# Softmax sums divided out after the values, and layer 0's experts through one ring of split chunks

**Profile.** One profiled execution on the slowest core, in us unless ns is written; L12 is line 12 of the kernel. 1 busy time (PEld: TensorE's weight loads), 2 busy tenths in 40 slices (PEclk: granted clock), 3 DMA queues, 4 the chain that ended last, 5 costly groups with the idle time before them and its releaser, 6 DMA issues. The chain is left out here.

```text
span 1550.5 us, 15031 instructions
## 1 busy us (share of the span) xinstructions
PE 1217.0 (78%) x5695; PEld 761.0 (49%) x5695; DVE 600.9 (39%) x1156; ACT 424.7 (27%) x828; POOL 226.3 (15%) x243
## 2 busy tenths in 40 slices
PE   3399788859998749999999961978798737868771
PEld 0285344448877635555555531845477612323330
DVE  0426654333335452433334326376555430100002
ACT  1233433333223202323323313434444300100001
POOL 1111646300000000100000002127400000000001
PEclk7599999969999859999999995898899759998995
DMA  9422586732331208999999973230144339999992
GB/s 338 151 89 109 224 305 267 283 145 99 109 109 55 109 27 306 376 370 346 348 353 341 346 268 137 96 109 1 55 163 163 136 145 423 428 425 429 427 404 96
DMA packets 59444, 353.08 MB, mean 228 GB/s; under 512 B 4896, under 2 KB 6960, under 8 KB 39920
## 3 DMA queue, kind: packets, MB, share of 16 engines
q1 hardware_dynamic: 46032, 300.39, 50.4%
q0 software_dynamic: 13056, 50.74, 8.6%
q10 hardware_dynamic: 288, 1.05, 0.2%
HBM read 335.28 MB, written 16.88 MB: 227 GB/s over the span
## 5 line engine op out<-in xcount | busy, mean ns | idle before, releaser
L914 PE MATMUL bank<-rounded 128*128 128x512 f32 (+2 forms) x560 | 214.6, 383 | 36.0 <-DVE rounded L1609 32.3
L905 PE MATMUL bank<-wslot,arena 128*128 128x512 f32 x512 | 225.7, 599 | 6.4 <-DVE arena L1926 6.0
L915 PE MATMUL bank<-rounded 128*128 128x512 f32 (+2 forms) x560 | 213.1, 381 | 0.0
L916 PE MATMUL bank<-rounded 128*128 128x512 f32 (+2 forms) x560 | 212.7, 380 | 0.0
L1609 DVE TENSOR_TENSOR rounded<-wslot,rounded 128x512 fp32r<-128x512 f32 (+1 forms) x176 | 114.5, 658 | 203.4 <-ACT rounded L1305 203.4
L1230 PE MATMUL bank<-wslot,arena 128*64 128x512 f32 x480 | 157.4, 654 | 30.9 <-DMA wslot<-in_w_expert_up 13.2
L1305 ACT CAST rounded<-wslot 128x512 fp32r<-128x512 f32 (+1 forms) x176 | 103.8, 595 | 243.7 <-PE bank L916 220.6
L905 PEld LDWEIGHTS bank<-wslot,arena 128*128 128x128 f32 x512 | 96.5, 191 | 125.6 <-issue 122.5
L914 PEld LDWEIGHTS bank<-rounded 128*128 128x128 f32 x560 | 108.4, 194 | 58.5 <-POOLq L309 16.4
L1230 PE MATMUL bank<-arena 128*64 128x512 f32 x288 | 109.5, 651 | 20.4 <-DMA arena<-in_w_expert_down 5.5
L916 PEld LDWEIGHTS bank<-rounded 128*128 128x128 f32 x560 | 108.0, 193 | 20.0
(11 more groups left out here) (217 smaller groups left out, 1505.2 us busy)
## 6 DMA issues: line engine op xcount, KB each, us to landing
wslot<-in_w_expert_gate SPq DMA_DIRECT2D x27, 2048.0 KB, 9.5
wslot<-in_w_expert_up SPq DMA_DIRECT2D x26, 2048.0 KB, 9.9
wslot<-in_w_mod SPq DMA_DIRECT2D x24, 2048.0 KB, 8.1
wslot<-in_w_expert_down SPq DMA_DIRECT2D x24, 2048.0 KB, 14.9
wslot<-in_w_in SPq DMA_DIRECT2D x12, 2048.0 KB, 8.0
arena<-in_w_expert_down SPq DMA_DIRECT2D x7, 2048.0 KB, 17.7
arena<-in_w_expert_up SPq DMA_DIRECT2D x6, 2048.0 KB, 14.0
y_rows<-arena POOLq DMA_DIRECT2D x22, 512.0 KB, 10.2
```

Source lines behind the costliest of these rows:

```text
L905: ins = pe.matmul(dst, lhs(k), rhs(k), start=first and k == 0, stop=last and k == n - 1)
L914: pe.matmul(dst, hi(k, i), w_hi[:, 0:n], start=k == 0, stop=False)
L915: pe.matmul(dst, lo(k, i), w_hi[:, 0:n], start=False, stop=False)
L916: ins = pe.matmul(dst, hi(k, i), w_lo[:, 0:n], start=False, stop=k == kn - 1)
```

**Timings so far.**

| | before |
|---|---|
| median of 3 runs | 1554.76 us (1548.99 to 1555.91) |
| profiled execution | 1552.01 us, span 1550.5 us |
| PE busy | 1217.0 us (78%) |
| PE weight load busy | 761.0 us (49%) |
| DVE busy | 600.9 us (39%) |
| ACT busy | 424.7 us (27%) |
| POOL busy | 226.3 us (15%) |
| DMA | 353.08 MB, mean 228 GB/s |
| granted TensorE clock | 0.887 |

**Task.**

```python
def softmax_with_sink(logits, sink):
    m = jnp.maximum(jnp.max(logits, axis=-1, keepdims=True), sink)
    e = jnp.exp(logits - m)
    return e / (jnp.sum(e, axis=-1, keepdims=True) + jnp.exp(sink - m))
...
p = jax.nn.softmax(mla_scores(qn_b, qr_b, kn_all, kr_all), axis=-1)   # the other branch
return jnp.einsum('bhqk,bkhd->bqhd', p, v_all)
...
def expert(acc, xs):
    wg, wu, wd, g = xs
    y = (jax.nn.silu(h @ wg) * (h @ wu)) @ wd     # h: tokens x 1024, wg, wu: 1024 x 512, wd: 512 x 1024
    return acc + g[:, None].astype(h.dtype) * y, None
```

**Patch.** In attention GpSimd no longer touches the exponents: they are turned as they are, and ScalarE copies both turned heads. GpSimd instead writes, for each head, the identity scaled by the reciprocals (a diagonal); per group of four pairs TensorE multiplies ones by the eight diagonals, which spreads the reciprocals over 64 rows of each head, and VectorE copies that and multiplies the group's result by it on its way to z.

In layer 0's experts gate and up become products of split operands too. The twelve chunks of an expert (four each of gate, up, and the down of the expert before) pass one ring of four buffers: ScalarE high, VectorE low, six matmuls of TensorE. The gathered rows are split as well. A slot is refilled once VectorE has split its fourth chunk. ScalarE reads out all of y, a turn later; stores come a turn later; the next rows are turned ahead of down; the rest of the routing arithmetic (`route_rest`) moves from the head of VectorE's loop to its end.

```diff
+        xgT_hi, xgT_lo = (carve_rounded(o, 1024).rearrange("p (k t) -> p k t", k=KD) for o in (5120, 0))
+        w_ring = [(carve_rounded(8704 + 2048 * j, D), carve_rounded(9728 + 2048 * j, D)) for j in range(QUARTERS)]
...
 # attention, TensorE
-                    for odd in range(2):
-                        pe.wait_ge(*S.at("pn", 2 * v + odd + 1))
-                        if v:
-                            pe.wait_ge(*S.at(("pta", "ptd")[odd], v))
+                    if v:
+                        pe.wait_ge(*S.at("pte", 2 * v))
+                    for n, odd in enumerate(turn_heads(v)):
+                        pe.wait_ge(*S.at("ex", 2 * v + max(n, odd) + 1))
...
+                def spread(g):
...
+                    for h in range(HEADS):
+                        pe.wait_ge(*S.at("dg", HEADS * g + h + 1))
+                        ins = pe.matmul(bank[4][h % 2 * HD:(h % 2 + 1) * HD, h // 2 * P:(h // 2 + 1) * P], ones_f,
+                                        diagonal[:, h, :], start=True, stop=True)
+                    ins.then_inc(S["sp"], 1)
 # attention, VectorE
-                    dve.tensor_copy(pT[v % 2][:, 1, 0:nk, :], bank[5][:, 0:nk * P].rearrange("p (c t) -> p c t", c=nk)
-                                    ).then_inc(S["ptd"], 1)
+                def divide(g):
...
+                    dve.tensor_copy(share_t, bank[4][:, :]).then_inc(S["spe"], 1)
...
+                    dve.tensor_tensor(z[:, i, o:o + BLK], bank[6][:, :], share_t, ALU.mult).then_inc(S["yev"], 1)
 # attention, GpSimd
-                        p = prob[v % 3][:, odd, 0:nk * P]
-                        pool.tensor_scalar(p, p, share_of(v)[:, odd:odd + 1], None, ALU.mult).then_inc(S["pn"], 1)
+                        pool.tensor_scalar(diagonal[:, 2 * c + odd, :], ident, share_of(v)[:, odd:odd + 1], None, ALU.mult
+                                           ).then_inc(S["dg"], 1)
 # experts of layer 0, TensorE
-                    product(bank[2][:, :], lambda k: xgT[:, k, :], lambda k: wg[:, k, :], KD).then_inc(w_used[0], 1)
-                    product(bank[3][:, :], lambda k: xgT[:, k, :], lambda k: wu[:, k, :], KD).then_inc(w_used[1], 1)
+                    for j in range(2):
+                        for q in range(QUARTERS):
+                            pe.wait_ge(*S.at("dl", step_of(e, j) + q + 1))
+                            hi, lo = w_ring[q]
+                            for k in (2 * q, 2 * q + 1):
+                                cs = slice(k % 2 * BLK, (k % 2 + 1) * BLK)
+                                pe.matmul(bank[2 + j][:, :], xgT_hi[:, k, :], hi[:, cs], start=k == 0, stop=False)
+                                pe.matmul(bank[2 + j][:, :], xgT_lo[:, k, :], hi[:, cs], start=False, stop=False)
+                                ins = pe.matmul(bank[2 + j][:, :], xgT_hi[:, k, :], lo[:, cs], start=False,
+                                                stop=k == KD - 1)
+                            ins.then_inc(S["du"], 1)
...
                     gate_up(e)
+                    turn_rows(e + 1)
                     down(e - 1)
-                    turn_rows(e + 1)
                     turn_act(e)
 # experts of layer 0, ScalarE
+                def turn(e, last=False):
+                    high(e, 0, range(3))
+                    if not isinstance(e, int) or e > 1:
+                        read_y(e - 2)
+                    read_act(e - 1)
+                    high(e, 0, [3])
+                    high(e, 1, range(3))
                     tanh_gate(e)
+                    high(e, 1, [3])
+                    high(e, 2, range(3))
+                    if not last:
+                        read_rows(e + 1)
+                    high(e, 2, [3])
 # experts of layer 0, VectorE
+                def turn(e, last=False):
+                    low(e, 0, range(3))
+                    read_act_d(e - 1)
+                    low(e, 0, [3])
+                    low(e, 1, range(3))
+                    activate(e)
+                    low(e, 1, [3])
+                    low(e, 2, range(3))
+                    multiply(e)
+                    if not last:
+                        read_rows_d(e + 1)
+                    low(e, 2, [3])
...
+                    turn(E - 1, True)
+                    route_rest(dve, lk, l, T)
```

More of the change, by code:

```diff
@@ L56 @@
 MWIDE = 4 * BLK
+QUARTERS = 4
+STEPS = 3 * QUARTERS
 def constants():
@@ L181, in trunk @@
         pT = [modbc[:, 1, 1024 * j:1024 * (j + 1)].rearrange("p (o c t) -> p o c t", o=2, c=4) for j in range(2)]
+        diagonal = modbc[:, 0, 1024:2048].rearrange("p (h t) -> p h t", h=HEADS)
+        share_t = carve(15360, BLK)
+        ones_f = rt[:, 0:HD]
         def parts(o):
@@ L370, in w_view, with step_of @@
             return wslot[s][:, 0:KD * n].rearrange("p (k n) -> p k n", k=KD)
+        def step_of(e, part):
+            if isinstance(e, int) and e == 0:
+                return part * QUARTERS
+            return e * STEPS - QUARTERS + part * QUARTERS
         wd_view = wslot[2][:, :].rearrange("p (k n) -> p k n", k=KF)
@@ L475, in share_of, with turn_heads @@
         def share_of(v):
-            return pair_cols(80, v)
+            return small[:, 80 + 2 * (v % 8):82 + 2 * (v % 8)]
         def max_of(v):
-            return pair_cols(88, v)
+            return pair_cols(96, v)
+        def turn_heads(v):
+            return (1, 0) if v >= 5 and v % 4 == 1 else (0, 1)
         def rcol(o, n):
@@ L1062, in turn @@
                     g, br, i, h2, k0, nk = pairs[v]
-                    for odd in range(2):
-                        pe.wait_ge(*S.at("pn", 2 * v + odd + 1))
-                        if v:
-                            pe.wait_ge(*S.at(("pta", "ptd")[odd], v))
+                    if v:
+                        pe.wait_ge(*S.at("pte", 2 * v))
+                    for n, odd in enumerate(turn_heads(v)):
+                        pe.wait_ge(*S.at("ex", 2 * v + max(n, odd) + 1))
+                        if odd == 0 and n:
+                            pe.wait_ge(*S.at("spe", (v - 1) // 4))
                         for c in range(nk):
@@ L1086, in values @@
                     ins.then_inc(S["pv"], 1)
+                def spread(g):
+                    if g == 0:
+                        pe.wait_ge(*S.at("one", 1))
+                    pe.wait_ge(*S.at("pte", 2 * min(4 * g + 5, len(pairs))))
+                    for h in range(HEADS):
[3 more added lines that the diff above has]
+                    ins.then_inc(S["sp"], 1)
                 done = 0
-                for v in range(len(pairs) + 3):
+                for v in range(len(pairs) + 4):
                     if v < len(pairs):
                         scores(v)
+                    if v >= 7 and v % 4 == 3:
+                        spread((v - 7) // 4)
                     if 2 <= v < len(pairs) + 2:
                         turn(v - 2)
-                    if v >= 3:
+                    if 3 <= v < len(pairs) + 3:
                         values(v - 3)
@@ L1185, in down @@
                     for k in range(KF):
-                        pe.wait_ge(*S.at("dl", e * KF + k + 1))
+                        pe.wait_ge(*S.at("dl", step_of(e + 1, 2) + k + 1))
                         for c in range(2):
[L1188 to L1192, removed]
+                            hi, lo = (v[:, c * BLK:(c + 1) * BLK] for v in w_ring[k])
+                            pe.matmul(bank[5 + c][:, :], auT_hi[:, k, :], hi, start=k == 0, stop=False)
+                            pe.matmul(bank[5 + c][:, :], auT_lo[:, k, :], hi, start=False, stop=False)
+                            ins = pe.matmul(bank[5 + c][:, :], auT_hi[:, k, :], lo, start=False, stop=k == KF - 1)
+                        ins.then_inc(S["du"], 1)
                 def down_last():
@@ L1412, in read_turned @@
                     nk = pairs[v][5]
-                    act.wait_ge(*S.at("pt", 2 * v + 1))
                     if v >= 2:
                         act.wait_ge(*S.at("pv", v - 1))
[L1416 to L1426, removed]
+                    for n, odd in enumerate(turn_heads(v)):
+                        act.wait_ge(*S.at("pt", 2 * v + n + 1))
+                        act.copy(pT[v % 2][:, odd, 0:nk, :],
+                                 bank[4 + odd][:, 0:nk * P].rearrange("p (c t) -> p c t", c=nk)).then_inc(S["pte"], 1)
+                for v in range(len(pairs) + 2):
                     if v < len(pairs):
                         exponents(v)
-                    if 2 <= v < len(pairs) + 2:
+                    if v >= 2:
                         read_turned(v - 2)
-                    if v >= 7 and (v - 7) % 4 == 0:
-                        read_group((v - 7) // 4)
                 barrier("act", act)
@@ L1496, in read_act, with high @@
                     act.copy(auT_hi[:, :, :], bank[4][:, :].rearrange("p (k t) -> p k t", k=4)).then_inc(S["ath"], 1)
[L1498 to L1503, removed]
+                def high(e, part, qs):
+                    for q in qs:
```

(103 more changed lines are left out.)

45 lines of the change are left out of this document (19 added, 26 removed).

**Effect.** The kernel now needs 2.3% less time.

The changed kernel takes 1516.52 us (median of 4 runs, 1512.52 to 1521.14) against 1555.34 us before (median of 4 runs, 1548.99 to 1556.15): a ratio of 0.9765, 95% interval 0.9744 to 0.9786. The profiled execution took 1521.14 us, its span is 1519.3 us, 31.2 us less than before.

A forecast was written before the change was run, and what follows sets the result against it. TensorE bounds layer 0's experts before the change; afterwards VectorE sets the turn, TensorE close behind. Loop 28 us less 2 given back, attention 8: 1555 - 26 - 8 = 1521 us, between 1496 and 1546.

The forecast's parts named there:

- The size of the loop's gain: Layer 0's experts: a turn falls from 21.2 us to about 19.3 us, saving 28 us over 15 turns.
- That VectorE sets the turn: Layer 0's experts: VectorE's 18.1 us, about 19 with gaps, sets the turn, with TensorE close behind at about 18 us.
- The transfers: Layer 0's experts: weights must come faster, with DMA share already 0.94 at 357 GB/s; that may hold the turn near 19 us.
- Filling the ring and the moved routing arithmetic: Layer 0's experts: filling the four-chunk ring and the moved routing arithmetic give back about 2 us of the loop's saving.
- Attention in layer 1: GpSimd's 2 x 1.57 us a pair leaves the chain; 0.4 us saved on each of 16 pairs, 6 us.
- Attention in layer 0: GpSimd leaving the chain saves 2 us in layer 0's attention, where modulation weights stream in between.
- The way to the other side: Layer 0's experts: the splitting chain starves TensorE, its clock falls, a turn takes 22.5 us, the kernel 1567 us; slower: 0.07.

**Why the prediction was right, and which of its steps failed.**

The main cause of the measured outcome is TensorE's time for gate and up in layer 0's experts. A split product of 512 columns takes 0.227 us at full clock. Three of them take 0.68 us for each chunk of 128 rows, and the one float32 product that they replace took 0.865 us (two records, 0.432 us apart). The turn of an expert fell from 21.24 us to TensorE's floor of 17.76 us, and somewhat above. With a fourth product of the same size added to each of these 16 groups, and all else of the change kept, the turn was 21.39 us and the kernel took 1559.95 us, ratio 1.0044 to before: the gain was gone. So the new order of the work did not make the gain; TensorE had stood for only 0.4 us of a turn before.

The Trainium skill says in FP8 and Floating Point Precision, section TensorE Precision Notes, that a true float32 product takes four passes through the array; the trace nearly agrees, with 0.865 us for one float32 product and 4 x 0.227 = 0.907 us for four split ones.

The total came out well in part by luck. The sum had 28 us from the experts' loop, 8 us from attention and 2 us given back, 34 us in all. The medians lie 38.8 us apart, but attention gave nothing that the times resolve. What filled its place was not forecast: 5.2 us at the end of the experts, and a loop that gained more than 28 us in the traces of two other kernels with the same code for the experts.

Point by point:

- **The size of the loop's gain.** Predicted: 28 us, a turn of about 19.3 us. Measured: 28.3 us in the profiled execution, the slowest of its four, a mean turn of 19.0 us. Two kernels with the same code for the experts and another attention gained 33.5 and 34.3 us there. In the profiled execution the sum held by steps that offset each other: the ordinary turns are shorter than forecast, 18.5 us on average, and one turn is 28.1 us.
- **That VectorE sets the turn (missed).** Five smaller operations and twelve differences at their mean of 1.22 us were summed to 18.1 us. The mean of one instruction overlaps its neighbours: four differences in a row take 4.63 us, 1.16 us each, and VectorE is busy 94.79 us in 100, or 16.8 us of a turn, when nothing else holds it. TensorE sets the turn. With half of the weights' bytes not loaded all turns but the first were 17.76 us and TensorE was busy 100 us in 100; with half of VectorE's difference columns left out most of the turns were the same 17.76 us. The 0.7 us between 17.76 and the 18.5 us of the changed kernel are read as late weights of down meeting a VectorE that is 91% busy: either relief removed them, in one run each. The other two kernels with the same experts' code had only 0.25 and 0.15 us of them.
- **The transfers.** The prediction let them hold the turn near 19 us. They do run at a share of 0.99 and 396 GB/s, and they cost those few tenths of a microsecond, not a bound of their own: with full loads and VectorE relieved they reached 416 GB/s and the turn was still 17.76 us.
- **A wait nobody forecast.** GpSimd's loads for layer 1, 2 MB and more, now stand in the queue ahead of a store of y, because the stores come a turn later. The store landed after 25.8 us, ScalarE waited 6.7 us for it between two casts, TensorE stood for 6.3 us, during which its clock fell to the lower level, and one turn took 28.1 us. It takes full transfers as well: with half of the weights' bytes not loaded and the loads left where they are, the store landed after 12.2 us and the turn was 17.76 us. With these loads behind the last store that turn took 18.1 us and the kernel 1507.98 us (0.9698, 0.9666 to 0.9731).
- **Filling the ring and the moved routing arithmetic, 2 us given back (missed).** The ring's filling shows as a first turn of 17.1 us against 15.7 us before; the 0.6 us more ahead of it are less than that stretch differs between executions. The end gained 5.2 us: the last store of y took 6.7 us from its issue to the first gather behind it, against 11.3 us before. The first weights of layer 1 are now issued at 865.5 to 875.9 us, well ahead of that store at 888.5 us, since slots come free as soon as they are split; before, the last of them went out at 919.2 us, just ahead of the store at 919.9 us. The store landed after 2.8 us, against 7.3 us before. This is read from the two traces and was not tried by itself. The routing arithmetic (4.9 us of small operations) runs beside down's products.
- **Attention in layer 1, 6 us gained (missed, wrong sign).** It took 5.8 us more in the profiled execution, 103.0 us against 97.2 us. About 3 us of that go with the clock of this execution: in three kernels with the same attention code the stretch took 99.9 to 100.3 us, with a granted clock of 0.80 to 0.86 in its first 25 us and not 0.73. What set the clock there stays open. The step that failed is that GpSimd's scaling was on the path: late in the stage the unchanged kernel already had TensorE back to back, 3.81 us a pair (scores 1098.16 and 1101.97 us), and the changed one has the same 3.81 us. What was new there is a wait: VectorE was told to divide a finished group ahead of the next pair's maxima, and stood for TensorE's spread reciprocals. With the division behind those maxima, and nothing else changed, the stretch took 96.9 us, 3.0 to 3.4 us less than the same code without the swap in executions of a like clock, and the kernel took 1506.67 us (0.9705, 0.9679 to 0.9730). Even so nothing is gained on the 97.2 us from before: the time from the first to the last scores fell from 64.6 to 62.8 us, and what follows the last scores, now with spreading and division in it, rose from 32.6 to 34.1 us.
- **Attention in layer 0, 2 us gained.** It was 3.1 us, and 6.2 us with the division behind the next maxima, of which only 0.6 us are that swap's at the same clock. With attention put back as it was, the kernel took 1518.37 us, within the spread of the 1516.52 us: attention's part of the change did nothing that the times resolve.
- **The way to the other side** (a starved TensorE with a fallen clock) did not come: the granted clock is 1.00 in 680 to 860 us, with TensorE busy 97 to 98%. Only in the long turn, while TensorE stood for 6.3 us, did the clock fall to its lower level, for 6.8 us.

The busy row of a stretch with the long turn in the changed kernel: TensorE is busy 43.34 of 50 us, and the mean clock is 0.93 (columns: PE, PEld, DVE, ACT, POOL, clock, DMA share, GB/s):

```profile
650.00:700.00 50.00, 43.34 (x195) 35.52 (x194) 39.78 (x41) 35.47 (x44) 3.62 (x5) 0.93 0.92 354
```

**What to carry to other kernels.**

Where TensorE bounds a float32 stage at full clock and VectorE and ScalarE have room, three split products instead of one float32 product pay, as long as the splitting leaves VectorE some room. Here it kept VectorE busy for 91 to 95% of the time, and transfers that came a little late were not fully made up for. Whoever delays a store or an evacuation by a turn should look at what then stands ahead of it in the same queue. Work that waits for another engine belongs behind the work whose inputs already lie ready: one swapped pair of calls was worth about 4 us here at equal clocks. Whoever compares a stretch in two traces should compare the granted clock in it too.

**What the runs showed of the hardware.**

- A float32 product of 512 columns takes 0.865 us at a granted clock of 1.00, 5% less than four split ones at 0.227 us each. (The turns with one and with four, 21.24 and 21.39 us, lie closer together, since TensorE stood for 0.4 us of the first.)
- Split products stand 0.227 us apart at a granted clock of 1.00. The Trainium skill gives 215.7 ns from start to start for 512 columns at 2.4 GHz (TensorE: Matmul & The Clock Gate, section "Wait — 56ns, not 53.3ns?"); here it is 11 ns more, which is 0.8 us in the 72 products of a turn.
- Four differences of 1024 columns in a row take 4.63 us on VectorE, though one is recorded with 1.22 us: here the sum of means overstates them by some 5%.
- A store of 0.5 MB issued 6.4 us behind 2 MB on GpSimd's queue needed 25.8 us to land while the weights' queue kept the DMA share near 1.0. With half of the weights' bytes not loaded (share 0.86) such a store, issued 5.7 us behind the same 2 MB, needed 12.2 us.
- The same code of layer 1's attention took 99.9 to 103.0 us in five kernels; its first 25 us had a granted clock of 0.80 to 0.86 where it took 99.9 to 100.3 us, and 0.73 where it took 102.9 and 103.0 us.
